# Weight rows stored so that neighbouring DMA engines read neighbouring rows

## The edit

The order of the 128 rows of a pair in memory is permuted on the host: partition 4q + k (q from 0 to 31, k from 0 to 3) finds its row at place 32k + q. The transfer's source pattern undoes it: it goes over q outside, k inside, and so hands the rows to the partitions as before. Each row is the same 16 KB. A DMA engine that serves partitions 4q to 4q+3 now reads places q, 32+q, 64+q, 96+q, which lie 512 KB apart, and the engine of the next four partitions reads the places next to these; before, the engine read four places in a row (64 KB), and the next engine the next four. For the two first transfers a row is one half (8 KB) of its 16 KB. Destination, sizes, number of transfers, order, waits and all other instructions stay.

```diff
--- before.py
+++ after.py
@@ -61,6 +61,7 @@
 RING = 15
 HELD = 7
 PAIRS = SLABS // 2
+RUN = 4
 
 
 XBC_TILES = 12
@@ -367,6 +368,10 @@
 
         block = ctx.enter_context(nc.Block())
 
+        def in_partitions(rows):
+
+            return rows.rearrange("(k q) d -> q k d", k=RUN)
+
         @block.sync
         def _(sp):
             for n in range(2):
@@ -374,7 +379,7 @@
                 for k in ((0,), (1, 2, 3))[n]:
                     quarter = slice(4 * k, 4 * k + 4)
                     sp.dma_start(xt[:, quarter, :], x_t[:, quarter, :]).then_inc(x_landed[k], 16)
-                sp.dma_start(slab(n), weights[0, :, n * D:(n + 1) * D]).then_inc((first_landed, pair_landed[0])[n], 16)
+                sp.dma_start(slab(n), in_partitions(weights[0, :, n * D:(n + 1) * D])).then_inc((first_landed, pair_landed[0])[n], 16)
             sp.dma_start(consts[:, :], consts_in).then_inc(consts_landed, 16)
             sp.dma_start(wdt[:, :, :], w_dt).then_inc(wdt_landed, 16)
             sp.dma_start(relb[0:BUCKETS, :], rel_bias).then_inc(rel_landed, 16)
@@ -390,7 +395,7 @@
                 if n >= HELD:
                     sp.wait_ge(slab_used, 2 * (n - HELD) + 2)
                 at = 2 * (n % HELD)
-                sp.dma_start(ring[:, at:at + 2, :].rearrange("p b d -> p (b d)"), weights[n]) \
+                sp.dma_start(ring[:, at:at + 2, :].rearrange("p b d -> p (b d)"), in_partitions(weights[n])) \
                   .then_inc(pair_landed[n % HELD], 16)
             for n in range(2):
                 half = slice(n * W, (n + 1) * W)
@@ -1624,7 +1629,7 @@
         a["conv_w"][0].reshape(CONV, XBC_TILES, P).transpose(2, 1, 0).reshape(P, XBC_TILES * CONV),
         tiles(a["conv_b"][0], XBC_TILES), wide(a["dt_bias"]), wide(a["a_log"]), wide(a["d_skip"])]
     shared = {
-        "weights": weights.reshape(PAIRS, 2, P, D).transpose(0, 2, 1, 3).reshape(PAIRS, P, 2 * D),
+        "weights": weights.reshape(PAIRS, 2, P // RUN, RUN, D).transpose(0, 3, 2, 1, 4).reshape(PAIRS, P, 2 * D),
         "w_dt": dt.reshape(NC, P, SSM_HEADS).transpose(1, 0, 2),
         "consts_in": constants(),
         "gains_in": np.concatenate([a["ffn_norm"][0].reshape(J, -1), a["final_norm"].reshape(J, -1),
```

## The program it belongs to

```python
hn = rms_norm(x, attn_norm)
q, k, v, z, xbc, dt = split(hn @ w_in)          # w_in: 2048 x 5648
att = rms_norm(attention(q, k, v, rel_bias), attn_out_norm)
y = rms_norm(ssd(silu(conv(xbc)), dt, ...) * silu(z), ssm_out_norm)
x = x + concat(att, y) @ w_out                  # w_out: 2048 x 2048
h = rms_norm(x, ffn_norm)
eidx, gates = top16 of (h @ peer_wq) against subkeys, 8 heads     # peer_wq: 2048 x 2048
x = x + sum_k gelu(h . peer_u[eidx_k]) * gates_k * peer_v[eidx_k] # rows of 2048 floats
out = rms_norm(x, final_norm)
```

## Where the time went without the edit

| what | value |
|---|---|
| time, median of 3 | 448.56 us (446.77 to 451.6) |
| the profiled execution's own time | 443.81 us |
| its span on the slowest core (core 7) | 441.9 us |
| spans of the 8 cores | 434.9 to 441.9 us |
| granted TensorE clock, by core | 0.906 to 0.926 |
| TensorE matmul busy | 378.9 us, 86% |
| VectorE, ScalarE, GpSimd busy | 36%, 24%, 16% |
| moved by the core's DMA | 140.83 MB, mean 319 GB/s |
| last weight transfer issued | at 223.7 us |

### Its profile

One profiled execution on the slowest core, in us unless ns is written; L12 is line 12 of the kernel. 1 busy time (PEld: TensorE's weight loads), 2 busy tenths in 40 slices (PEclk: granted clock), 3 DMA queues, 4 the chain that ended last, 5 costly groups with the idle time before them and its releaser, 6 DMA issues.

```text
span 441.9 us, 9020 instructions; the slowest of 8 cores (434.9 to 441.9 us)
## 1 busy us (share of the span) xinstructions
PE 378.9 (86%) x3884; PEld 259.4 (59%) x3884; DVE 157.2 (36%) x370; ACT 107.6 (24%) x218; POOL 70.2 (16%) x81
## 2 busy tenths in 40 slices
PE   5899999999998999946555588999899999887575
PEld 5688787777754767831222256877766666654111
DVE  1727433222544122210300755496443334332001
ACT  2202201200055210000000026785533332333000
POOL 0001200000000000000100047332134544431000
PEclk8696999999999999988687878999999999999769
DMA  7999999999999999999999889999999999999980
GB/s 194 324 332 338 324 341 341 337 340 331 344 341 331 337 346 334 336 337 346 331 351 335 311 260 306 328 338 330 325 332 333 301 336 331 334 329 336 321 294 32
DMA packets 16701, 140.83 MB, mean 319 GB/s; under 512 B 3359, under 2 KB 3913, under 8 KB 4685
## 3 DMA queue, kind: packets, MB, share of 16 engines
q1 hardware_dynamic: 6862, 82.66, 55.5%
q0 software_dynamic: 9504, 56.45, 38.7%
q10 hardware_dynamic: 296, 1.14, 0.9%
HBM read 150.90 MB, written 0.27 MB: 342 GB/s over the span
## 4 chain that ended last, share of the span: by engine, by line
PE 60%; DMA 29%; DVE 5%; issue 3%; ACT 2%; SPq 0%; DVEq 0%; POOLq 0%; ACTq 0%
PE ps L647 16%; DMA ring<-in_v_tab,swapped 9%; PE ps L979 9%; DMA ring<-in_weights 8%; DMA ring<-in_u_tab,wanted 7%; PE ps L634 6%; PE ps L991 5%; PE ps L882 3%; PE ps L1064 3%; PE ps L860 3%; DMA ring<-in_x_t 3%; DMA ring<-in_u_tab,eidx 3%; PE ps L701 2%; PE ps L903 2%; PE ps L785 1%
## 5 line engine op out<-in xcount | busy, mean ns | idle before, releaser
L647 PE MATMUL ps<-xg,ring 128*128 128x256 f32 x320 | 75.3, 395 | 5.0 <-DMA ring<-in_weights 3.6
L647 PEld LDWEIGHTS ps<-xg,ring 128*128 128x128 f32 x320 | 62.3, 197 | 17.8 <-DMA ring<-in_weights 3.8
L979 PEld LDWEIGHTS ps<-consts,ring 128*128 128x128 f32 x512 | 56.2, 143 | 25.7 <-issue 11.1
L979 PE MATMUL ps<-consts,ring 128*128 128x128 f32 x512 | 65.3, 280 | 6.7 <-DMA ring<-in_u_tab,wanted 4.4
L1064 PE MATMUL ps<-ring,vx 128*32 128x512 f32 x256 | 38.3, 672 | 8.2 <-DMA ring<-in_v_tab,swapped 7.0
L435 POOL DMA_INDIRECT ring<-in_u_tab,wanted x28 | 28.0, 998 | 41.1 <-PE ps L979 17.5
L634 PE MATMUL ps<-ring,uq 128*32 128x256 f32 x256 | 20.8, 477 | 14.7 <-DMA ring<-in_weights 13.9
L577 ACT ACTIVATE vx<-ps 128x512 f32<-128x512 f32 x44 | 24.4, 600 | 28.1 <-PE ps L979 28.0
L577 ACT ACTIVATE conv<-ps 128x512 f32<-128x512 f32 x44 | 24.7, 598 | 22.5 <-PE ps L979 22.4
L435 POOL DMA_INDIRECT ring<-in_v_tab,swapped x24 | 24.1, 1002 | 28.2 <-PE ps L979 17.0
L414 POOL IOTA rs_row<- 128x128 f32 x1 | 0.2, 242 | 167.9 <-DVE uq L1383 167.9
(11 more groups left out here) (276 smaller groups left out, 441.5 us busy)
## 6 DMA issues: line engine op xcount, KB each, us to landing
ring<-in_weights SPq DMA_DIRECT2D x37, 2048.0 KB, 29.5
ring<-in_x_t SPq DMA_DIRECT2D x4, 512.0 KB, 12.1
ring<-in_weights SPq DMA_DIRECT2D x2, 1024.0 KB, 12.0
conv<-in_subkeys ACTq DMA_DIRECT2D x1, 1024.0 KB, 14.3
ring<-in_u_tab,wanted POOLq DMA_INDIRECT x28, 29.3
consts<-in_consts_in SPq DMA_DIRECT2D x1, 424.0 KB, 15.9
ring<-in_v_tab,swapped POOLq DMA_INDIRECT x24, 34.5
hops<-scratch_bias POOLq DMA_DIRECT2D x8, 32.0 KB, 10.6
```

Of the source, the lines that this page charges most:

```text
L647: last = pe.matmul(ps[:, m % 2, 0:W], slab(n)[:, c * P:(c + 1) * P], xg[:, c, :], start=(c == 0), stop=(c == NC - 1))
L979: last = pe.transpose(ps[:, turn_bank(4 * at + q), i * P:(i + 1) * P], ring[:, row_slot(m), c * P:(c + 1) * P], ident)
```

## On the chip

The kernel now needs 2.2% more time.

The changed kernel took 451.15 us (median of 7 executions, 447.19 to 462.45), the kernel before 449.88 us (median of 7 beside it, 446.77 to 452.95). The ratio of the compared executions is 1.0221, 95% interval [1.0112, 1.0329]; the ratio of the two medians is 451.15 / 449.88 = 1.003. So the two kernels took the same time by their medians, and the changed one took longer by the compared executions. The comparison leaves out executions in which one die lags behind the other, but it kept two (450.54 and 451.15 us) in which pairs of cores on both dies ran at a lowered clock, and so the 2.2% can't be understood without the clock of each core. These two average 450.8 us, and 450.8 / 1.0221 gives 441 us for the kernel before: all seven of its times lie above that, so the executions behind the base of the ratio are not these seven, and their clocks are not on record.

A forecast was written before the change was run, and what follows sets the result against it. The prediction took the kernel to be bound by its transfers during the weights; 448.6 us less 1.4 us from a 0.6% faster stream gave 447.2, put at 447 us, with a range of 441 to 452 us.

The forecast's parts named there:

- Transfers bound the kernel during the weights: From the second weight slice to the weights' end: DMA engines nine tenths or more busy, 324 to 351 GB/s, transfers the bound.
- The place of rows matters little, 0 to 2% of rate: Weights' stream: new read addresses give 0 to 2% of rate, likeliest 0.6%, since randomly placed gathers reach 317 to 325 GB/s.
- The forecast gain: Weights' stream, some 235 us: 0.6% more rate saves 1.4 us; the gathers are not touched.
- A faster stream pulls the end forward almost in full: End of the weights and the gathers behind it: move earlier almost in full; 1% of rate is worth 2.3 us.
- the base from which the gain was subtracted: Whole kernel: 448.6 us less 1.4 gives 447.2, put at 447 because the profiled execution took less than the median.
- The feared way to a slower time: Weights' stream: rows 512 KB apart cut 338 to 325 GB/s, 9 us more, 458 us; slower by over 1%: chance 0.16.
- The feared way to a clear gain: Weights' stream: 64 KB distance between engines' reads had made them meet; 350 GB/s saves 8 us, 440 us; over 1% faster: 0.28.

## Looking back

### Why the prediction was right about the stream and wrong about the measured ratio

The main cause of the measured 1.0221 is TensorE's granted clock, which is lowered in most executions on one or more pairs of cores, with either kernel (where the trace shows it, by a stretch at 0.81 of 2.4 GHz), and not the order of the rows. Within one execution of the changed kernel a pair with a mean clock of 0.87 took 441.2 and 442.4 us and a pair with 0.93 took 431.6 and 427.3 us; from 280 to 350 us a core of the first pair had 0.79 and moved 282 GB/s, one of the second 1.00 and 330 GB/s. Repeated on one chip, the unchanged kernel before alone gave 435.24 to 457.41 us in 18 executions; the changed kernel had a ratio of 1.0013 [0.9902, 1.0123] to it there, and in a third set the medians were 446.59 us changed and 446.56 us before. That the clock costs this time and that the order does not is shown; that the executions behind the base of the 1.0221 had no lowered core is inferred from its size, since their clocks are not on record. The executions by the mean clocks of their cores (a core below 0.90 is called lowered, one at 0.90 or more is at full clock); the first set is that of the 1.0221, the second and third are the later repeats:

| set | kernel | no core below 0.90 | some core below 0.90 | median span of cores at 0.90 or more |
|---|---|---|---|---|
| first | changed | none | 7: 447.19 to 462.45 us | 430.65 us |
| second | before | 4: 435.24 to 439.41 us | 14: 448.11 to 457.41 us | 431.85 us |
| second | changed | 2: 435.25 to 437.28 us | 4: 446.1 to 449.13 us | 430.15 us |
| third | before | 3: 439.22 to 441.95 us | 8: 441.7 to 463.32 us | 433.95 us |
| third | changed | 1: 438.22 us | 7: 444.29 to 474.07 us | 431.5 us |

By the medians of each row an execution with a lowered core takes 9 to 12 us longer than one without, and the change is worth about 2 us. The second and third set ran on two chips, and the kernel before alone differs by 2.1 us between them (431.85 and 433.95 us), as much as the change is worth; so only rows of one set may be compared. Within the sets the gain holds for each of the four pairs of cores: in all eight comparisons at full clock the changed kernel's median span is shorter, by 1.2 to 3.2 us.

- Transfers bound the kernel during the weights: right for a core at full clock, where the DMA engines are busy 1.00 from 60 to 180 us in both kernels. Not right for a core at 0.81. There a slab's 32 matmuls take 8.62 instead of 7.10 us, the places of the ring into which weights are brought come free late, the stream falls to 287 and 262 GB/s in two windows, the last weight transfer is issued at 237.4 instead of 218.1 us, and the core spans 448.6 instead of 432.5 us in the same execution.
- The place of rows matters little, 0 to 2% of rate: held. On cores at full clock the stream went from 339 to 342 up to 341 to 343 GB/s on one chip. In the first pair of profiles it went from 336 to 338 up to 341 to 343 GB/s, but there the unchanged kernel itself is lower than on the other chip, so that pair overstates the order. Cores at 0.90 or more span 1.7 us less (430.15 against 431.85) and 2.45 us less (431.5 against 433.95); with half of the matmuls of the ten costliest slabs left out in both kernels the median core spans 2.3 us less (429.4 against 431.7). The forecast gain was 1.4 us. The Trainium skill, "HBM Reference", section "Specifications (TRN2)", gives a core about 358 GB/s when both cores of a memory domain read; that the stream stood at 336 to 342 GB/s before and rose by a few GB/s fits under that bound.
- A faster stream pulls the end forward almost in full: held for full-clock cores. On one chip the last weight transfer was issued at 217.3 instead of 219.35 us (medians of eight cores), and the spans are 1.7 us shorter. With half of the matmuls of the ten slabs left out it was 0.9 us for the issue and 2.3 us for the span, so the two go together only roughly.
- The step that failed is the base from which the gain was subtracted, and with it the granted clock, which the sum put at nothing without a reason. The prediction took 1.4 us off the median of 448.6 us, rounded down because the profiled execution had taken 443.81 us, and so treated the two times as one with a little scatter. They were two things: the profiled execution had all cores at 0.906 or more, while the executions behind the median, 446.77 us and more, lie where the table has executions with lowered cores (in the later sets not one without a lowered core was over 441.95 us). A lowered core costs 9 to 12 us, six times and more of the 1.4 us that the sum was about, and no rival named it as a way to a longer time. The two changed executions behind the ratio average 450.8 us and have lowered cores, and 450.8 / 1.0221 = 441 us is a base as of executions without one; against the lowest of the kernel's seven listed times, 446.77 us, the same two would be 1.009. That the range of 441 to 452 us held the changed kernel's median of 451.15 us is partly luck: it is as wide as the step from no lowered core to one.
- The feared way to a slower time, rows 512 KB apart at each engine and the stream at 325 GB/s, did not come: in none of its profiles did a core of the changed kernel with a clock of 1.00 from 60 to 180 us move under 340 GB/s there. The feared way to a clear gain, 350 GB/s, did not come either.

Two things stay open. No trace here shows which engine read which rows, so why the new order gains 2 us is not shown, only that it does. And in the first set 38 of the changed kernel's 56 cores were below 0.90; in the two later sets together it was 28 of 112, and 72 of 232 for the kernel before. The clocks of the kernel before in the first set are not on record; its seven times, 446.77 to 452.95 us, all lie where the later sets have executions with lowered cores. The later sets give no sign that the change lowers the clock more often, with the kernels side by side on one chip. Why the first set had so much of it was not found; 19 of 28 pairs of cores against 14 of 56 for the same kernel is much for a draw at one rate, so something about that chip or that time may differ.

### What to carry to other kernels

When a kernel on all eight cores keeps both TensorE and its transfers near their limits, look at the clock of each core of each execution before explaining a difference of 1 to 3%, and compare cores at the same clock: here that resolved 2 us where the executions of one kernel scattered by 20. Compare them on one chip: the kernel before alone differed by 2.1 us between two. A repeat of the unchanged kernel is the cheapest experiment, and here it was the one that decided. Whoever permutes rows by the transfer's pattern should look at the outermost dimension of the pattern first: at 32 all 16 DMA engines carried the stream, at 4 it fell to 108 GB/s and the kernel took 985.17 us.

### What the runs showed of the hardware that was not expected

- The granted clock fell by pairs of cores (0 and 1, 2 and 3, 4 and 5, 6 and 7). In one execution cores 2 and 3 had 0.821 and 0.820 while cores 0 and 1 of the same die had 0.915 and 0.919; the first two spanned 460.5 and 460.4 us, the other two 432.8 and 435.1 us.
- A three-dimensional source pattern made SyncE's issue of a 2 MB transfer longer, a median of 535 ns instead of 328 ns. It cost nothing that shows here: on the slowest core SyncE stood some 200 us in all waiting for free places in the ring.
- With 4 as the outermost dimension a transfer of 128 rows of 16 KB used as much as a quarter of the engines: DMA share 0.26 and 108 GB/s, against 1.00 and 341 to 343 GB/s with 32.
